# A second buffer for the value pages of a paged attention, fetched one group further ahead

## The chip, the cores and the metric

The kernel runs on one core of a Trainium2 chip. The metric is the time of one execution on the device in microseconds (us), the median of the runs shown.

## The reference

One decoder layer over a prompt of 2048 tokens (with 16 learned tokens in front) and, beside it, one decoding step for 8 sequences with 8192 past tokens each. Each layer has two groups of heads that read the same normed input.

```
xn   = rms_norm(h) ; proj = xn @ w_in            (1024 x 4096)
HGRN2 group (4 heads, state 128 x 128):
   S_t = diag(f_t) S_{t-1} + (1 - f_t) i_t^T ;  o_t = S_t^T q_t
   y_rec = rms_norm(o) * silu(gate)
DiffAttn group (4 heads, two score maps each):
   o = (softmax(Q1 K1^T / 8) - lambda softmax(Q2 K2^T / 8)) V
   y_att = rms_norm(o) * (1 - lambda_init) * silu(gate)
h <- h + concat(y_rec, y_att) @ w_out ; y = rms_norm(h)
```

For the 8 sequences K and V of the past come from a paged cache: 64 pages of keys and 64 of values a sequence, found by a page table. A page is 128 tokens x 512 numbers of float32, 256 KB. All 512 + 512 pages are read once, 268 MB.

## The kernel before

**Two phases.** The first phase does the prompt's attention, 16 tiles of 128 tokens. The second phase does the prompt's HGRN2 recurrence and the output projection, again 16 tiles (t = 0 to 15), then a tail for the last 16 tokens and the 8 new ones. The decoding step's attention over its pages is spread over both phases, 16 key pages and 16 value pages a tile. In the code the second phase's tiles count on: it = t + 16, NT = 16. g is the group of four tiles that makes one sequence's scores; tiles 0, 4, 8 and 12 of the second phase are *opening* tiles, which also do one sequence's softmax. The others are called *ordinary* here. The values lag the keys by four tiles.

**Pages in a tile.** VectorE takes the keys, in 8 slots s = 0 to 7 of two pages: a product with the query (L1551) and a sum (L1556). They are called K0 to K7. The keys have two buffers, `Kt[:, s % 2]`. TensorE takes the values, in 4 groups of four pages, s = 0, 2, 4, 6 (`value_quad`, L559), called V0, V2, V4, V6. A prime (V0') means the next tile's. In the second phase all the values go through one place, `Vt`, of four pages: a group's load starts when the group ahead of it has been multiplied.

**The tile's own work.** A tile of the recurrence goes through 8 levels, l = 0 to 7. At each level TensorE makes a product (L1016 for level 0, L1021 for the others), for which it waits until VectorE has scaled the level's operands (L1993, L1994); VectorE then copies the product's masked part (L2437, L2443) and prepares the next level (L2001, L2002). Beside the levels each engine has other work written between them (`beside_level` on TensorE: halves of the input projection, L807 and L826, quarters of the output projection, L938, and V2, V4, V6). In an ordinary tile VectorE does K0 ahead of the levels, K1 to K6 at levels 1 to 6, and K7 behind the state's update (L2029). In an opening tile K1 comes ahead of the levels, K2 to K6 at levels 2 to 6. TensorE does V0 ahead of the levels; V2 at level 0, V4 at level 4 (opening: 3), V6 at level 7. Then come a transpose (L1030), the tile's output (L1037, L1038), for which the last masked copy must be done, and the state product (L1043); the next tile's projections (L826) follow.

**The queue.** SyncE issues the loads of keys and values of the second phase, in an order written by hand in `late_slots`; an issue waits for its buffer, and all behind it wait too. Ahead of the pages it must read their numbers into registers (`page_numbers`, eight at a time). The prompt's turned x of a later tile is loaded by it too (`turned_x`, L2378). All page loads are issued at the same line, L2303, in `page_pair`. GpSimd issues other loads and stores.

Of the kernel before, what the change touches and what calls it, by code (L numbers as in the profile page):

```python
# [8 lines left out]
BF16 = mybir.dt.bfloat16  # L9
# [6 lines left out]
D = 1024  # L16
DC = D // P
G = 512
H = 4
NT = 16  # L20
# [4 lines left out]
HC = 2 * H  # L25
# [68 lines left out]
def head_before(t, h, n=1):  # L94
    q = t * H + h - n
    return (q // H, q % H) if q >= 0 else None


class Rounds:
# [39 lines left out]
ONE_ON = 1  # L139
# [15 lines left out]
def after(value, free):  # L155

    return value + free


def need(eng, sem, value):  # L160

    if isinstance(value, int) and value <= 0:
        return
    eng.wait_ge(sem, value)


def build(nc, x_prompt, x_sample, cache_k, cache_v, state_hgrn, page_table, meta_tokens, norm_w, w_in, w_out,
# [8 lines left out]
    vc = cache_v[0].rearrange("g t h d -> g t (h d)")  # L176
# [14 lines left out]
    with ExitStack() as ctx:  # L191
# [3 lines left out]
        def sem(name):  # L195
            return ctx.enter_context(nc.semaphore(name))
# [23 lines left out]
        U = sb("U", [P, D])  # L220
# [11 lines left out]
        Vt = sb("Vt", [P, 2, 2, G])  # L232
        qb = sb("qb", [P, G])
        sc = sb("sc", [P, 2, NPG + 1, HC])
        pst = sb("pst", [P, 16 * HC])
# [11 lines left out]
        PTs = sb("PTs", [P, 2, G])  # L247
# [60 lines left out]
        qPX = PTs[:, 0, H * TR:2 * H * TR].rearrange("p (h t) -> p h t", h=H)  # L308
        fX = PTs[:, 0, 2 * H * TR:3 * H * TR].rearrange("p (h t) -> p h t", h=H)
        kX = Pflat[:, 3 * G:4 * G]  # L310
        kmX = [PTs[:, 1, :], tmpD[:, :]]
        tail_place = [Vt, Kt] + [W[:, n, 4 * u:4 * u + 4, :].rearrange("p (a c) n -> p a c n", a=2) for n in (0, 3, 2) for u in range(2)]
        SX = W[:, 1, :, :].rearrange("p c n -> p (c n)").rearrange("p (s v) -> p s v", v=P)
# [6 lines left out]
        PD = ctx.enter_context(nc.psum_tensor("PD", [P, G], F32))  # L320
# [18 lines left out]
        k_st = sem("k_st"); v_st = sem("v_st")  # L339
        dve = sem("dve")  # L340
        k_load = [sem("k_load0"), sem("k_load1")]; v_load = [sem("v_load0"), sem("v_load1")]
        va_load = [sem("va_load0"), sem("va_load1")]
        k_used = sem("k_used"); v_used = sem("v_used"); pst_ready = sem("pst_ready"); t_load = [sem(f"t_load{n}") for n in range(8)]
        d_om = sem("d_om"); d_cmb = sem("d_cmb"); d_mx = sem("d_mx"); d_row = sem("d_row"); d_mxT = sem("d_mxT"); d_mxd = sem("d_mxd")
# [42 lines left out]
        def _(pe):  # L387
# [153 lines left out]
            def value_quad(it, s, g):  # L541

                if g == 0:
                    return
                if s == 0:
                    pe.wait_ge(pst_ready, it + (-3))
                if g < 8:
                    ring = Vt
                    for half in range(2):
                        if g < 4:  # L550
                            pe.wait_ge(va_load[half], (it * 4 + (s // 2 + 1 - 16)) * 32)
                        else:
                            pe.wait_ge(v_load[half], (it * 4 + (s // 2 + 1 - 64)) * 32)
                else:
                    q = 4 * (it - 2 * NT) + s // 2
                    ring = tail_place[q % 8]
                    pe.wait_ge(t_load[q % 8], 64 * (q // 8 + 1))
                for j in range(4):
                    mm = pe.matmul(PD[32 * j:32 * j + HC, :], pst[:, (2 * s + j) * HC:(2 * s + j + 1) * HC], ring[:, j // 2, j % 2, :],  # L559
                                   start=False, stop=False, skip_group_check=True)  # L560
                mm.then_inc(v_used, 1)

# [121 lines left out]
            for c in range(DC):  # L684
                mm = pe.transpose(Pw[:, c * TR:(c + 1) * TR], U[0:TR, c * P:(c + 1) * P], ident[0:TR, 0:TR])
# [5 lines left out]
            for i, b in enumerate(FIRST):  # L691
# [6 lines left out]
                for c in range(DC):  # L698
                    for j in range(4):
                        mm = pe.matmul(bank[32 * j:32 * j + TR, 0:P], xTt[:, c, :], W[:, b, c, j * P:(j + 1) * P],  # L700
                                       start=(c == 0), stop=(c == DC - 1))
                mm.then_inc(full, 1)
                for c in range(DC):
                    mm = pe.matmul(PS[:, b, :], xT[:, c, :], W[:, b, c, :], start=(c == 0), stop=(c == DC - 1))  # L704
# [4 lines left out]
            for h in range(H):  # L709
                mm = pe.transpose(Pw[:, h * TR:(h + 1) * TR], oh[0:TR, h * P:(h + 1) * P], ident[0:TR, 0:TR])  # L710
            mm.then_inc(pw_full, 1)
            fill_pw(("qTX", 0))
            for h in range(H):
                mm = pe.transpose(Pw[:, h * TR:(h + 1) * TR], qX[0:TR, h * P:(h + 1) * P], ident[0:TR, 0:TR])
# [44 lines left out]
            for a in range(4):  # L759
                for h in range(H):  # L760
                    mm = pe.matmul(PS[32 * h:32 * h + 32, a, :], QzT[:, h, :], KT[:, h, a * G:(a + 1) * G], start=True, stop=True)
# [3 lines left out]
            for b in range(5):  # L765
                n = NB + b
                fill_pw(("tl", b))
                pe.wait_ge(tl_exp, (1, 1, 2, 2, 3)[b])
                if b < 4:
                    for u in range(4):  # L770
                        mm = pe.transpose(Pw[:, u * P:(u + 1) * P], Ptl[:, b * G + u * P:b * G + (u + 1) * P], ident[:, :])
                else:
                    mm = pe.transpose(Pw[0:16, 0:P], Ptl[:, KEYS:KEYS + 16], ident[:, :])
# [8 lines left out]
            for h in range(H):  # L782
                mm = pe.matmul(Pw[0:16, h * P:(h + 1) * P], selh[:, h, :], tlo, start=True, stop=True)
# [274 lines left out]
            n = NT  # L1058
# [8 lines left out]
            for l in range(5):  # L1067
# [4 lines left out]
                for h in range(H):  # L1072
                    a = slice(h * TR, h * TR + 16)
                    lhs, rhs = (kT[:, a], qT[:, a]) if l == 0 else (Xl[l % 2][:, a], Xl[l % 2][:, a])
                    mm = pe.matmul(PS[0:16, 2 + l % 2, h * 16:(h + 1) * 16], lhs, rhs, start=True, stop=True)
# [12 lines left out]
            for h in range(H):  # L1088
                mm = pe.transpose(PT[0:TR, 1, h * P:(h + 1) * P], kT[:, h * TR:(h + 1) * TR], ident[:, :])
            mm.then_inc(t_pe, 1)  # L1090
            for b in range(NS):
# [3 lines left out]
                for h in range(H):  # L1095
                    a = slice(h * P, (h + 1) * P)
                    mm = pe.matmul(PS[:, 2 + b % 2, a], kmX[b % 2][0:TR, a], ib[0:TR, a], start=True, stop=True)
# [5 lines left out]
            for h in range(H):  # L1103
                a = slice(h * P, (h + 1) * P)
                mm = pe.matmul(PS[:, 0, a], kd[0:16, a], ib[0:16, a], start=True, stop=True)
# [3 lines left out]
            for h in range(H):  # L1109
                a = slice(h * P, (h + 1) * P)  # L1110
                pe.matmul(PO[0:TR, a], AX[0:16, h, :], ib[0:16, a], start=True, stop=False)
                pe.matmul(PO[0:TR, a], qPX[:, h, :], S_[:, a], start=False, stop=False)
                for b in range(NS):
                    mm = pe.matmul(PO[0:TR, a], QM[:, h, b * TR:(b + 1) * TR], SX[:, b * H + h, :], start=False, stop=(b == NS - 1))
# [19 lines left out]
        def _(act):  # L1134
# [244 lines left out]
            tail_out(2)  # L1379
            tail_out(3)  # L1380
            tail_out(4)
            squares_b = PTs[:, :, :].rearrange("p a n -> p (a n)")
            xT_flat = flat(xT[:, :, :])

            def d_exponent(k):
# [85 lines left out]
            n = NT  # L1471
# [822 lines left out]
        def _(sp):  # L2294
            def page_numbers(index, count):
                _, numbers = nc.values_load_multi_w_load_instructions(
                    pages[:, bass.ds(index, count)], engines=[mybir.EngineType.SP], min_val=0, max_val=kc.shape[0] - 1)
                return numbers

            def page_pair(cache, dst, pair, s, free, uses):  # L2300
                need(sp, free, uses)
                for u, page in enumerate(pair):
                    sp.dma_start(dst[:, u, :], cache[bass.ds(page, 1), :, :].rearrange("a t n -> t (a n)")).then_inc(s, 16)  # L2303
# [12 lines left out]
            def key_pair(it, s, pair):  # L2316
                page_pair(kc, Kt[:, s % 2], pair, k_load[s % 2], k_used, after(8 * it + (s - 1), TWO_FREE))

            def value_pairs(it, s, four):
                for half in range(2):  # L2320
                    page_pair(vc, Vt[:, half], four[2 * half:2 * half + 2], v_load[half], v_used, after(4 * (it - 4) + s // 2, ONE_ON))

            def late_slots(t, keys, values):

                it = t + NT
                key_pair(it, 0, keys[0:2])
                value_pairs(it, 0, values[0:4])
                key_pair(it, 1, keys[2:4])
                more_keys = page_numbers(16 * it + 8, 8)
                key_pair(it, 2, keys[4:6])  # L2330
                more_values = page_numbers(16 * (it - 4) + 8, 8)
                value_pairs(it, 2, values[4:8])
                key_pair(it, 3, keys[6:8])
                value_pairs(it, 4, more_values[0:4])
                key_pair(it, 4, more_keys[0:2])
                keys = page_numbers(16 * (it + 1), 8) if t + 1 < NT else None
                key_pair(it, 5, more_keys[2:4])
                values = page_numbers(16 * (it - 3), 8) if t + 1 < NT else None
                key_pair(it, 6, more_keys[4:6])
                value_pairs(it, 6, more_values[4:8])  # L2340
                key_pair(it, 7, more_keys[6:8])
                if t + 2 <= NT:
                    turned_x(t + 2)
                return keys, values

            load_tail(sp, xbuf, ax_in)
            load_x(sp, x0, ax0_in, 0)
# [20 lines left out]
            def turned_x(t):  # L2368

                if t == 0:  # L2370
                    sp.wait_ge(a_xn, NT + 1)
                    sp.wait_ge(xt_st, 16 * (NT + 1))
                elif t == 1:
                    sp.wait_ge(pj_full, pj.done((3, NT - 1)))
                else:
                    sp.wait_ge(proj, counted(t - 2, 2))
                if t < NT:
                    sp.dma_start(xB[t % 2].rearrange("p c t -> p (c t)"), xT_dram[t]).then_inc(x_in[t % 2], 16)  # L2378
                elif t == NT:
                    sp.dma_start(xbuf[:, 0:DC * TR], xT_dram[NT, :, 0:DC * TR]).then_inc(x_in[0], 16)  # L2380
# [2 lines left out]
            slots(NT - 1, ORDER_K, lambda: turned_x(1), 5)  # L2383

            keys, values = page_numbers(16 * NT, 8), page_numbers(16 * (NT - 4), 8)
            for t in range(NT):
                keys, values = late_slots(t, keys, values)

            sp.wait_ge(v_used, after(4 * 28, ONE_ON))
            tail_quad(sp, mybir.EngineType.SP, 0)  # L2390
# [90 lines left out]
```

## Time and profile before

| | |
|---|---|
| median of 3 runs | 2131.88 us (2128.11 to 2133.78) |
| the profiled execution | 2132.21 us, its span 2130.6 us |
| TensorE matmul busy | 1948.0 us (91%) |
| VectorE busy | 1610.8 us (76%) |
| ScalarE, GpSimd busy | 513.6 us (24%), 229.9 us (11%) |
| mean granted TensorE clock | 0.952 |
| moved by DMA | 356.66 MB, 167 GB/s on average |
| TensorE's waits for value pages, whole span | 25.5 us, 10 times |

In the profile PE is TensorE, DVE is VectorE, ACT is ScalarE, POOL is GpSimd, and SPq the queue of SyncE. L12 is line 12 of the kernel. The second phase's tile 0 begins near 1092 us, tile 1 near 1152; an ordinary tile takes 54.8 us.

### The profile page before, as it was taken

What the parts mean: (1) busy time and instruction counts of PE and PEld (TensorE: products, weight loads), DVE (VectorE), ACT (ScalarE), POOL (GpSimd) and SP (SyncE); (2) the same over time, 40 slices, a digit from 0 to 9 for tenths busy, and PEclk for the clock granted to TensorE, in tenths of its full rate; (3) what the DMA queues carried; (4) which work ended last, traced back from release to release, by engine and by line L of the source; (5) the groups of instructions that cost most, each with busy time, mean ns of one, the idle gap of its engine ahead of it and who ended that gap; (6) DMA issues with size and microseconds to landing.
All of it is one profiled execution on the core that took longest, in us unless ns stands there. A gap on an engine that the chain in (4) does not pass through costs nothing.

```text
span 2130.6 us, 33601 instructions
## 1 busy us (share of the span) xinstructions
PE 1948.0 (91%) x10618; PEld 1224.7 (57%) x10618; DVE 1610.8 (76%) x3464; ACT 513.6 (24%) x1274; POOL 229.9 (11%) x443
## 2 busy tenths in 40 slices
PE   7899999998998988988885999999999999999987
PEld 4445445544444444545664777677767776677543
DVE  3588777776777777777667788888888887888853
ACT  1233233333333433433310111111111111111110
POOL 1000122211111101111040000000000000000020
PEclk9899999989899999999987999999999999999978
DMA  6354466635344324365255555466536554555574
GB/s 233 104 173 144 153 213 205 195 111 165 130 149 153 130 83 144 121 220 195 102 174 181 183 188 172 164 193 192 187 123 191 193 185 161 180 192 175 186 230 123
DMA packets 165766, 356.66 MB, mean 167 GB/s; under 512 B 21040, under 2 KB 25920, under 8 KB 165600
## 3 DMA queue, kind: packets, MB, share of 16 engines
q1 hardware_dynamic: 131536, 240.41, 34.8%
q0 software_dynamic: 34064, 114.19, 16.3%
q8 instruction: 86, 1.41, 0.3%
q14 instruction: 80, 0.66, 0.1%
HBM read 322.52 MB, written 32.00 MB: 166 GB/s over the span
## 4 chain that ended last, share of the span: by engine, by line
PE 71%; DVE 18%; issue 5%; DMA 3%; ACT 2%; SPq 1%; POOLq 0%; POOL 0%; DVEq 0%; ACTq 0%
PE PT L421 15%; PE PS L826 9%; PE PS L807 9%; PE PS L938 8%; PE PD L559 5%; PE PS L503 5%; PE PO L527 4%; DVE sc L1556 3%; DVE Kt L1551 3%; PE PT L512 2%; DMA Vt<-in_cache_v_dram 2%; PE PS L1021 2%; DVE negm L1572 2%; PE PS L704 1%; PE PO L1037 1%
## 5 line engine op out<-in xcount | busy, mean ns | idle before, releaser
L421 PE MATMUL PT<-W,xT 128*128 128x512 f32 x960 | 443.5, 611 | 1.3 <-ACT xT L1157 1.3
L1551 DVE TENSOR_TENSOR Kt<-Kt,qb 128x1024 f32<-128x1024 f32 x256 | 312.1, 1219 | 14.5 <-DMA Kt<-in_cache_k_dram 14.2
L1556 DVE TENSOR_REDUCE sc<-Kt 128x16 f32<-128x1024 f32 x256 | 312.0, 1219 | 8.0
L421 PEld LDWEIGHTS PT<-W,xT 128*128 128x128 f32 x960 | 182.0, 198 | 199.3 <-issue 197.2
L938 PE MATMUL PS<-region 128*128 128x512 f32 x512 | 230.7, 593 | 0.5 <-ACT region L1402 0.5
L1194 ACT ACTIVATE Pr<-PS,negm 128x512 f32<-128x512 f32 (+7 forms) x192 | 165.2, 864 | 172.1 <-DVE negm L1570 154.3
L527 PE MATMUL PO<-region,PTs 128*128 128x128 f32 x1088 | 150.3, 290 | 27.1 <-issue 26.5
L527 PEld LDWEIGHTS PO<-region,PTs 128*128 128x128 f32 x1088 | 138.8, 201 | 45.9 <-issue 34.4
L1572 DVE TENSOR_REDUCE negm<-PS 128x1 f32<-128x640 f32 (+3 forms) x64 | 65.3, 1021 | 127.0 <-PE PS L503 127.0
L503 PE MATMUL PS<-region,Q 64*128 64x512 f32 (+3 forms) x640 | 146.9, 570 | 8.1 <-ACT Pr L1194 8.1
L559 PE MATMUL PD<-Vt,pst 128*8 128x512 f32 x912 | 125.8, 624 | 25.5 <-DMA Vt<-in_cache_v_dram 25.5
L807 PE MATMUL PS<-W,normw 128*128 128x256 f32 x496 | 148.6, 381 | 0.0
L938 PEld LDWEIGHTS PS<-region 128*128 128x128 f32 x512 | 92.4, 190 | 92.5 <-issue 91.8
L2160 POOL DMA_DIRECT2D Vt<-in_cache_v_dram x192 | 103.2, 537 | 375.3 <-PE PD L559 301.2
L1211 ACT ACTIVATE PTs<-PT 128x512 f32<-128x512 f32 (+3 forms) x160 | 85.1, 532 | 217.0 <-PE PT L512 216.8
L512 PEld LDWEIGHTS PT<-ident,Pr 128*128 128x128 f32 x544 | 63.0, 145 | 115.9 <-issue 102.9
L1570 DVE TENSOR_REDUCE negm<-PS 128x1 f32<-128x1024 f32 (+7 forms) x128 | 103.5, 850 | 26.8 <-PE PS L503 26.0
L512 PE MATMUL PT<-ident,Pr 128*128 128x128 f32 x544 | 95.7, 293 | 20.4 <-DVE Pr L1603 17.3
L826 PE MATMUL PS<-normw,W 128*128 128x128 f32 x960 | 112.2, 275 | 0.0
L826 PEld LDWEIGHTS PS<-normw,W 128*128 128x128 f32 x960 | 109.6, 192 | 0.9 <-issue 0.8
L807 PEld LDWEIGHTS PS<-W,normw 128*128 128x128 f32 x496 | 95.3, 192 | 13.3
L503 PEld LDWEIGHTS PS<-region,Q 64*128 64x128 f32 x640 | 54.8, 189 | 51.7 <-issue 35.8
(405 smaller groups left out, 2641.5 us busy)
## 6 DMA issues: line engine op xcount, KB each, us to landing
Kt<-in_cache_k_dram SPq DMA_DIRECT2D x512, 256.0 KB, 3.1
Vt<-in_cache_v_dram SPq DMA_DIRECT2D x264, 256.0 KB, 3.7
Vt<-in_cache_v_dram POOLq DMA_DIRECT2D x192, 256.0 KB, 4.3
W<-in_w_in_dram SPq DMA_DIRECT2D x4, 2048.0 KB, 18.9
xT_scratch<-xT POOLq DMA_DIRECT2D x16, 512.0 KB, 6.5
W<-in_w_in_dram POOLq DMA_DIRECT2D x4, 2048.0 KB, 10.4
region<-in_x_prompt_dram POOLq DMA_DIRECT2D x16, 448.0 KB, 4.1
out_dram<-region POOLq DMA_DIRECT2D x16, 448.0 KB, 3.4
```

Of the source, the lines that this page charges most:

```text
L421: mm = pe.matmul(Pj, xT[:, c, :], W[:, b, c, :], start=(c == 0), stop=(c == DC - 1))
L503: mm = pe.matmul(PS[:, 2 * s + a, 0:n], Q[rows, h, :], KT[rows, h, first + o:first + o + n], start=not ends, stop=True, skip_group_check=ends)
L512: mm = pe.transpose(Pw[:, u:u + P], Pr[:, PLACE[t, h, c][0], o + u:o + u + P], ident[:, :])
L527: mm = pe.matmul(PO[:, h * P:(h + 1) * P], PTs[:, n % 2, u * P:(u + 1) * P], V[:, k + u, h * P:(h + 1) * P], start=(k + u == 0), stop=(k + ...
L559: mm = pe.matmul(PD[32 * j:32 * j + HC, :], pst[:, (2 * s + j) * HC:(2 * s + j + 1) * HC], ring[:, j // 2, j % 2, :], start=False, stop=Fa ...
L807: mm = pe.matmul(PS[:, ROWS_BANK[b], a], rowsx, W[:, b, c, a], start=(c == 0 and a.start == 0), stop=(c == DC - 1), skip_group_check=True)
L826: mm = pe.matmul(PS[:, TURNED_BANK[b], h * P:(h + 1) * P], W[:, b, c, h * P:(h + 1) * P], x[:, c, :], start=(c == 0), stop=(c == DC - 1))
L938: mm = pe.matmul(PS[0:rows, b, :], yTs[:, c, 0:rows], Wo[:, c, b * G:(b + 1) * G], start=(c == 0), stop=(c == DC - 1))
L1194: act.activation(Pr[:, PLACE[t, h, c][s], 0:w], pair(s, w), ACT.Exp, bias=negm[:, h % 2, c, s:s + 1], accum_out=total).then_inc(p_done, 1)
L1551: link(ve.tensor_tensor(kp, kp, qb[:, :].unsqueeze(1).to_broadcast([P, 2, G]), ALU.mult))
L1556: ve.tensor_reduce(sc[:, g % 2, bass.ds(r16, 2), :].rearrange("p a c -> p (a c)"), kp.rearrange("p a (c d) -> p (a c) d", d=64), X, ALU.ad ...
L1572: link(ve.tensor_reduce(m, pair(s, w), X, ALU.max, negate=True))
```

## The change

The second phase's values get a second place of four pages, `second`, put together from tiles that are free there: both halves of `U`, half of `PTs`, and `kX`. From tile 1 on V2 and V6 go there and V0 and V4 into `Vt`. A group may then be loaded when the group two ahead of it has been multiplied. SyncE's list is written anew so that each value issue fetches the group that comes one later: where V2 was issued V4 now is, and so on, and the next tile's V0 stands between K5 and K6, where behind K6 the same tile's V6 stood. The next tile's K0, V2 and K1 are issued at the end of a tile. The two reads of page numbers between K4 and K6 change places. Tile 0 keeps its list, and adds V0', K0', V2' (when the state has been updated) and K1'. The place for ScalarE's throwaway squares becomes half of `PTs`, as BF16, since the other half now holds a page.

```diff
+def in_second(t, s):
+    return t > 0 and s % 4 == 2
+def of_ring(t, s):
+    if in_second(t, s):
+        return 2 * (t - 1) + s // 4
+    return s // 2 if t == 0 else 4 + 2 * (t - 1) + s // 4
...
+        second = [U[:, 0:G], U[:, G:D], PTs[:, 0, :], kX]
...
+        w_load = [sem("w_load0"), sem("w_load1")]
...
-                    ring = Vt
+                    ring = [Vt[:, j // 2, j % 2, :] for j in range(4)]
...
+                        elif in_second(it - NT, s):
+                            ring = second
+                            pe.wait_ge(w_load[half], (of_ring(it - NT, s) + 1) * 32)
                         else:
-                            pe.wait_ge(v_load[half], (it * 4 + (s // 2 + 1 - 64)) * 32)
+                            pe.wait_ge(v_load[half], (of_ring(it - NT, s) + 1) * 32)
...
-            squares_b = PTs[:, :, :].rearrange("p a n -> p (a n)")
+            squares_b = PTs[:, 1, :].bitcast(BF16)
...
             def value_pairs(it, s, four):
-                for half in range(2):
-                    page_pair(vc, Vt[:, half], four[2 * half:2 * half + 2], v_load[half], v_used, after(4 * (it - 4) + s // 2, ONE_ON))
+                before = 1 if (it, s) in ((NT, 0), (NT, 2), (NT, 4), (NT, 6), (NT + 1, 0)) else 2
+                used = after(4 * (it - 4) + s // 2 + 1 - before, ONE_ON)
+                for u, page in enumerate(four):
+                    need(sp, v_used, used)
+                    if in_second(it - NT, s):
+                        dst, done = second[u], w_load[u // 2]
+                    else:
+                        dst, done = Vt[:, u // 2, u % 2, :], v_load[u // 2]
+                    sp.dma_start(dst, vc[bass.ds(page, 1), :, :].rearrange("a t n -> t (a n)")).then_inc(done, 16)
...
+            def first_slots(keys, values):
...
                 key_pair(it, 7, more_keys[6:8])
-                if t + 2 <= NT:
+                turned_x(2)
+                value_pairs(it + 1, 0, values[0:4])
+                key_pair(it + 1, 0, keys[0:2])
+                sp.wait_ge(s_upd, after(1, ONE_ON))
+                value_pairs(it + 1, 2, values[4:8])
+                key_pair(it + 1, 1, keys[2:4])
+                return keys
+
+            def late_slots(t, keys):
+
+                it = t + NT
+                last = t + 1 == NT
+                more_keys = page_numbers(16 * it + 8, 8)
+                key_pair(it, 2, keys[4:6])
+                more_values = page_numbers(16 * (it - 4) + 8, 8)
+                value_pairs(it, 4, more_values[0:4])
+                key_pair(it, 3, keys[6:8])
+                value_pairs(it, 6, more_values[4:8])
+                key_pair(it, 4, more_keys[0:2])
+                values = None if last else page_numbers(16 * (it - 3), 8)
+                key_pair(it, 5, more_keys[2:4])
+                keys = None if last else page_numbers(16 * (it + 1), 8)
+                if not last:
+                    value_pairs(it + 1, 0, values[0:4])
+                key_pair(it, 6, more_keys[4:6])
+                key_pair(it, 7, more_keys[6:8])
+                if not last:
                     turned_x(t + 2)
-                return keys, values
+                    key_pair(it + 1, 0, keys[0:2])
+                    value_pairs(it + 1, 2, values[4:8])
+                    key_pair(it + 1, 1, keys[2:4])
+                return keys
```

## Rows read from the trace of the kernel before

**Rows 1.** Windows: stretch, then busy us (instructions) of each engine, clock, DMA share, GB/s.

```profile
core 0: us, PE busy (x) PEld busy (x) DVE busy (x) ACT busy (x) POOL busy (x), PEclk, DMA share, GB/s
...
1315.00:1380.00 65.00, 61.02 (x349) 42.59 (x349) 53.16 (x121) 7.45 (x19) 2.63 (x5) 0.97 0.50 162
1380.00:1544.00 164.00, 163.97 (x984) 122.50 (x983) 140.26 (x315) 22.07 (x59) 7.89 (x15) 1.00 0.58 185
```

**Rows 2.** TensorE's waits, 1170 to 2110 us: total, times, longest.

```profile
PE PD L559 <- DMA Vt<-in_cache_v_dram: 12.2, 4, 7.3
```

**Rows 3.** Timeline of TensorE, tiles 4, 8, 12, V2: start, length, operation, [idle before].

```profile
1348.33 1.04 PE L559 MATMUL PD<-Vt,pst 128*8 128x512 f32 x8 [1.05 <-DMA Vt<-in_cache_v_dram]
...
1579.01 1.04 PE L559 MATMUL PD<-Vt,pst 128*8 128x512 f32 x8 [1.78 <-DMA Vt<-in_cache_v_dram]
...
1810.92 1.30 PE L559 MATMUL PD<-Vt,pst 128*8 128x512 f32 x8 [2.15 <-DMA Vt<-in_cache_v_dram]
```

**Rows 4.** Chain of waits, tile 2: start, length, what (V4, level 7, output).

```profile
1245.88 0.98 PE PD L559 x8
...
1254.81 0.44 PE PS L1021 x4
...
1256.82 0.49 PE PO L1037 x2
```

**Rows 5.** Timeline of VectorE, tile 2: K6, level 7's operand, last masked copy.

```profile
1250.49 1.22 DVE L1551 TENSOR_TENSOR Kt<-Kt,qb 128x1024 f32<-128x1024 f32 x1
...
1253.21 0.42 DVE L1994 TENSOR_TENSOR Pr<-region 128x256 f32<-128x256 f32 x1
...
1256.34 0.43 DVE L2443 COPY_PREDICATED Pr<-Pr,PS 128x256 f32<-128x256 uint32 x1
```

**Rows 6.** Timeline of SyncE's queue, tile 2: K5, K6, V6, K7 issued.

```profile
1240.88 0.86 SPq L2303 DMA_DIRECT2D Kt<-in_cache_k_dram  x2
...
1246.31 0.86 SPq L2303 DMA_DIRECT2D Kt<-in_cache_k_dram  x2
1247.36 0.85 SPq L2303 DMA_DIRECT2D Vt<-in_cache_v_dram  x2
...
1249.41 0.85 SPq L2303 DMA_DIRECT2D Kt<-in_cache_k_dram  x2
```

**Rows 7.** DMA issues from 1246.2, 1169.1 and 1805.6 us: KB, median us to landing.

```profile
Kt<-in_cache_k_dram SPq DMA_DIRECT2D x2, 256.0 KB, 2.7
...
Kt<-in_cache_k_dram SPq DMA_DIRECT2D x2, 256.0 KB, 4.3
...
Kt<-in_cache_k_dram SPq DMA_DIRECT2D x2, 256.0 KB, 5.5
```

**Rows 8.** Timeline of SyncE's queue, tiles 4 and 12: K6 issued.

```profile
1365.78 0.86 SPq L2303 DMA_DIRECT2D Kt<-in_cache_k_dram  x2
...
1830.06 0.86 SPq L2303 DMA_DIRECT2D Kt<-in_cache_k_dram  x2
```

**Rows 9.** Timeline of VectorE, tiles 4 and 12: product of K6.

```profile
1370.14 1.22 DVE L1551 TENSOR_TENSOR Kt<-Kt,qb 128x1024 f32<-128x1024 f32 x1
...
1833.49 1.22 DVE L1551 TENSOR_TENSOR Kt<-Kt,qb 128x1024 f32<-128x1024 f32 x1
```

**Rows 10.** Windows of 1 us behind V2 of tile 12, columns as in rows 1.

```profile
1812.00:1813.00 1.00, 1.00 (x8) 0.85 (x5) 0.00 (x0) 0.00 (x0) 0.00 (x0) 0.50 0.00 0
...
1814.00:1815.00 1.00, 1.00 (x4) 0.80 (x3) 0.97 (x3) 0.00 (x0) 0.00 (x0) 0.50 1.01 389
```

**Rows 11.** Timeline of VectorE, tile 1: K0, masked copy of level 1, last masked copy.

```profile
1155.67 1.22 DVE L1551 TENSOR_TENSOR Kt<-Kt,qb 128x1024 f32<-128x1024 f32 x1
...
1175.82 0.15 DVE L2437 COPY mpart<-ident 128x1 f32<-128x1 f32 x1 [5.38 <-PE PS L1021]
...
1201.30 0.43 DVE L2443 COPY_PREDICATED Pr<-Pr,PS 128x256 f32<-128x256 uint32 x1
```

**Rows 12.** Timeline of SyncE's queue, around tile 1: V0, then K4 to K6.

```profile
1148.68 2.55 SPq L2303 DMA_DIRECT2D Vt<-in_cache_v_dram  x4
...
1180.41 11.72 SPq L2303 DMA_DIRECT2D Kt<-in_cache_k_dram  x6
```

More of the change, by code:

```diff
@@ L551, in value_quad @@
                             pe.wait_ge(va_load[half], (it * 4 + (s // 2 + 1 - 16)) * 32)
+                        elif in_second(it - NT, s):
+                            ring = second
+                            pe.wait_ge(w_load[half], (of_ring(it - NT, s) + 1) * 32)
                         else:
-                            pe.wait_ge(v_load[half], (it * 4 + (s // 2 + 1 - 64)) * 32)
+                            pe.wait_ge(v_load[half], (of_ring(it - NT, s) + 1) * 32)
                 else:
                     q = 4 * (it - 2 * NT) + s // 2
-                    ring = tail_place[q % 8]
+                    ring = [tail_place[q % 8][:, j // 2, j % 2, :] for j in range(4)]
                     pe.wait_ge(t_load[q % 8], 64 * (q // 8 + 1))
                 for j in range(4):
-                    mm = pe.matmul(PD[32 * j:32 * j + HC, :], pst[:, (2 * s + j) * HC:(2 * s + j + 1) * HC], ring[:, j // 2, j % 2, :],
+                    mm = pe.matmul(PD[32 * j:32 * j + HC, :], pst[:, (2 * s + j) * HC:(2 * s + j + 1) * HC], ring[j],
                                    start=False, stop=False, skip_group_check=True)
@@ L2319, in value_pairs @@
             def value_pairs(it, s, four):
-                for half in range(2):
-                    page_pair(vc, Vt[:, half], four[2 * half:2 * half + 2], v_load[half], v_used, after(4 * (it - 4) + s // 2, ONE_ON))
-            def late_slots(t, keys, values):
-                it = t + NT
+                before = 1 if (it, s) in ((NT, 0), (NT, 2), (NT, 4), (NT, 6), (NT + 1, 0)) else 2
[8 more added lines that the diff above has]
+            def first_slots(keys, values):
+                it = NT
                 key_pair(it, 0, keys[0:2])
@@ L2335, in late_slots @@
                 key_pair(it, 4, more_keys[0:2])
-                keys = page_numbers(16 * (it + 1), 8) if t + 1 < NT else None
+                keys = page_numbers(16 * (it + 1), 8)
                 key_pair(it, 5, more_keys[2:4])
-                values = page_numbers(16 * (it - 3), 8) if t + 1 < NT else None
+                values = page_numbers(16 * (it - 3), 8)
                 key_pair(it, 6, more_keys[4:6])
@@ L2385, in _ @@
             keys, values = page_numbers(16 * NT, 8), page_numbers(16 * (NT - 4), 8)
-            for t in range(NT):
-                keys, values = late_slots(t, keys, values)
+            keys = first_slots(keys, values)
+            for t in range(1, NT):
+                keys = late_slots(t, keys)
             sp.wait_ge(v_used, after(4 * 28, ONE_ON))
```

## The prediction

> **What bounds the kernel now.** I read the stretches first. The ordinary tiles of the second phase keep TensorE without a gap (163.97 us of 164), at the full clock, and VectorE at 140 of the same 164; in the opening tile 4 TensorE is busy 61 of 65 [rows 1]. Then TensorE's waits: from tile 1 on only four were for value pages, 12.2 us in all [rows 2]. The timeline places three of them in the opening tiles 4, 8 and 12, 1.05, 1.78 and 2.15 us [rows 3]; the longest, the 7.2 that are left, is in tile 1. None is in an ordinary tile. That is all that a second buffer can take away.
>
> Then one ordinary tile, tile 2, on three engines. The chain of waits is pure TensorE, yet it is nearly tied: TensorE starts the output product (L1037) at 1256.82 [rows 4], and VectorE's last masked copy, which it needs, starts at 1256.34 and takes 0.43, so ends at 1256.77 [rows 5]. VectorE runs without a gap from level 2 up to there. VectorE thus has 0.05 us to spare: whatever makes it late behind level 1 makes the tile longer. It needs the seventh key pair, K6, at 1250.49 [rows 5]. SyncE issues K6 at 1246.31 and 1246.83 [rows 6] and the pair lands 2.7 us later [rows 7], the second at 1249.5. The margin is 1.0 us.
>
> **What the change adds: values ahead of K6.** In the old order V6 goes behind K6. In the new one the next tile's V0 goes ahead of K6, behind the second read of page numbers. Two costs.
>
> *Issue.* The reads of page numbers stay two, one ahead of K5 and one ahead of K6, 4.6 us each (K5 ends at 1240.88+0.86, K6 starts at 1246.31 [rows 6]); they only swap. V0' may start when V4 has been read: V4 starts at 1245.88 and takes 0.98 [rows 4], so 1246.86, and some 0.15 for the handover: 1247.0. Four value issues push what follows by 2.05 (first value 1247.36, K7 1249.41 [rows 6]). K6 is then issued at 1249.05 and 1249.57 instead of 1246.31 and 1246.83.
>
> *Transfer.* K6 now has 1 MB ahead of it. The nearest row is K3 of tile 1, a pair straight behind four value pages and nothing else: 4.3 us to landing, against 2.7 for K6 alone [rows 7]. The same pattern in tile 12, with a GpSimd load beside it, took 5.5 [rows 7]. Below, the cost is bounded by 2.7 (the values don't hold it up at all), above by 5.5. I take 4.3, as V0' has no other load beside it. K6 lands at 1249.57+4.3 = 1253.9, against 1250.5 wanted: VectorE stalls 3.4 us, TensorE loses 3.35.
>
> The Trainium skill (DMA: Bandwidth & Descriptors, HWDGE ordering) says that each DMA engine takes the descriptors of SyncE's queue in ring order; the 4.3 against 2.7 agrees. Its fit for one DMA of the GpSimd path (Anatomy of one DMA), 2.0 us and the bytes over 436 GB/s, would estimate 5.6 us from V0's first issue to the end of 1.57 MB, where the row gives 2.57+4.3 = 6.9; by it the stall would be 1.3 us smaller, and the time near 2156. The row is taken.
>
> Ordinary tiles that issue a next V0: 2, 3, 5, 6, 7, 9, 10, 11, 13, 14. The stall can't be caught up: the next tile starts from TensorE's delayed output product, and SyncE's waits are locked to the same tile. **10 x 3.35 = +33.5.** Tile 15 issues no next V0 and reads no numbers, tile 0 keeps its order: 0 each.
>
> **Opening tiles 4, 8, 12.** K6 reaches VectorE 2.05+0.52+4.3 = 6.9 us behind its old first issue. VectorE wants it 4.36 us behind that in tile 4 (1365.78, 1370.14) and 3.43 in tile 12 (1830.06, 1833.49) [rows 8, 9]; mean 3.9, stall 3.0, three times 9.0. The old waits go: TensorE feeds level 1, for which VectorE stands, so they are worth their full length, 1.05+1.78+2.15, and in tile 12 some 0.6 more, as the clock was at half behind the wait [rows 3, 10]: 5.6. **Sum +3.4.**
>
> **Tile 1.** V2 is now issued once tile 0's state update is done, near 1153.5, and is there by 1160. The wait of 7.2 us goes. It isn't worth 7.2: VectorE takes over. It idled 5.38 [rows 11], and its chain to the last masked copy at 1201.30 had no other gap: 5.4. Against it K0: it is now behind V0 (first issue 1148.68, four took 2.55 [rows 12]), so issued to 1151.8, landed 1156.1, wanted 1155.67 [rows 11]: 0.4. K6: last of the group of six that starts at 1180.41 and ends 11.72 later [rows 12], so first issued at 1191.3; wanted 5.85 ahead of 1201.30 (as in tile 2, 1250.49 to 1256.34), at 1195.45; stall 6.9-4.2 = 2.7. **Sum -2.3.** TensorE's 2.1 us for V0 of tile 1 stay: V0 is issued at the same moment.
>
> **The clock.** TensorE reaches level 7 at 1254.81 [rows 4], VectorE's input for it is ready at 1253.21+0.33 [rows 5]: margin 1.2, so it now idles 2.2 us at that place and some tenths twice behind it. Behind the wait of 2.15 us in tile 12 the granted clock was 0.50 (1.2 GHz) for the slices from 1812 to 1815 [rows 10], and the value group took 1.30; behind that of 1.78 in tile 8 the group took 1.04, as ever [rows 3]. Three us at half clock hold back at most 1.6; since TensorE then waits for VectorE once more, I take 1.2. Half of 12 further tiles: **+7**. Ends: 0, and all 12 at 1.6, 19.
>
> **What costs nothing.** Every K other than K6 and tile 1's K0 is where it was, or earlier: K4 no longer waits behind V4's release, K7 is issued at 1250 and wanted 10 us later, K0' and K1' follow VectorE. The three new places for pages (U, half of PTs, kX) lie idle in those tiles. The squares written as BF16 are one ScalarE operation a tile that nothing waits for, at most a few tenths in the tail. Four other semaphore waits of TensorE are met long before.
>
> **The sum.** 33.5+3.4-2.3+7 = +41.6, on the profiled execution's own time: 2132.2 (span 2130.6 and 1.6 around it) gives 2173.8. The median of the runs shown is 2131.9, 0.3 lower, so 2174 stands. Ends: landing at 2.7 takes 1.6 from each of 14 tiles and the clock term goes: 41.6-22.4-7 = +12, 2144. Landing at 5.5 adds 1.2 x 14 and the clock 12: +70, 2202.
>
> **Rivals.** *The key pair isn't held up* (0.08). If K6's data passed the values' data and the 1.0 us margin covered the rest, only gains stay: 5.4-0.4 in tile 1 and 5.6 in the opening tiles, 10.6 us: 2122. For it: the chain blames value pages for those waits, and nothing else. Against: all pairs issued behind values landed at 4.3 or later, and the issue alone slips 2.7 us, past the margin of 1.0. It decides where K6 lands less than 1 us later than now. The Trainium skill's best practice of double-buffering (Trainium Kernel Development and Optimization) would have it come out this way; the four waits of 12.2 us agree that a single buffer stalls, the ten ordinary tiles have no such wait to cure.
>
> *It evens out* (0.05). Stalls of 0.8 to 1.1 us a tile, 14 of them, against the gains of 10.6: within 0.3%, 2126 to 2138. It wants K6 back at 2.7 to landing and V0' issued as soon as the numbers are read, as if V4 were read by 1246.3; the rows say 1246.86.
>
> *K6 and what follows is much later* (0.07). With K7 and the next x behind it in the queue, K6 shares the engines with 1 MB more, so it lands at 5.5 or later, and every tile takes the half clock: 2202 and above. For it: with more traffic around, pairs took 5.5. Against: the queue behind a pair ought not to delay it.
>
> *Forecast* (0.80): K6 2 to 4.5 us late in each tile, 2144 to 2202.
>
> **How the numbers follow.** Most likely 2174. The range 2145 to 2202 leaves out the first two rivals and the top, 2 in 10. 0.3% is 6.4 us, about what a measurement of this kernel can tell from no change. Faster by more 0.08, within 0.05, slower by more 0.87.
>
> **What the profile after would show.** Right: TensorE's waits for Vt gone but for 1.5 us in tile 0 and 2.1 at the start of tile 1; a new wait of VectorE's key product (L1551) for a DMA, about 3.4 us, once a tile, 14 times; a wait of TensorE's level product (L1021) for VectorE, 2 us in ordinary tiles; ordinary tiles 58 us long instead of 54.8; SyncE issuing K6 2.7 us later within the tile. Wrong: no wait of L1551 for a DMA (then the first rival), or the new wait at another key pair. What would upset it: page numbers read faster than 4.6 us, or key pairs passing values in the DMA engines.

## The result and the profile after

The changed kernel takes 2193.07 us (median of 4 runs, 2187.68 to 2197.38) against 2132.83 (4 runs, 2128.11 to 2136.08): ratio 1.0283, 95% interval 1.0251 to 1.0314. It is 60 us slower. The forecast was 2174, in a range of 2145 to 2202. The profiled execution after has a span of 2195.8 us at a mean granted clock of 0.941 of full speed, before 2130.6 at 0.952.

In the changed file the same lines stand 14 to 17 further down: the key product L1551 is L1568, the value group L559 is L576, the level group L1021 is L1038, the value issues are L2345, the key issues L2320.

VectorE's waits from 1095 to 2170 us (total, times, longest) have a line of the key product that was not there before:

```profile
DVE Kt L1568 <- DMA Kt<-in_cache_k_dram: 57.2, 14, 5.2
```

Fourteen waits for a key pair, one in each of the tiles 1 to 14. TensorE's waits from 1170 us on, where [rows 2] stood:

```profile
PE PS L1038 <- DVE Pr L2011: 57.5, 15, 6.8
```

Nearly all of it is level 7's product, in the ordinary tiles 3.3 us on average (2.40 to 4.25). No wait for a value page is left in that stretch, so the second buffer did what it can do: V2 of tile 4, which waited 1.05 us in [rows 3], now starts without an idle stretch ahead of it.

```profile
1355.24 1.04 PE L576 MATMUL PD<-Vt,pst 128*8 128x512 f32 x8
```

What took its place is best seen in tile 2. The timeline of SyncE's queue, answering to [rows 6]: K5, then V0 of the next tile, K6 and K7 in one run of four, then x.

```profile
1242.63 0.86 SPq L2320 DMA_DIRECT2D Kt<-in_cache_k_dram  x2
1248.81 1.89 SPq L2345 DMA_DIRECT2D Vt<-in_cache_v_dram  x4
1250.88 2.25 SPq L2320 DMA_DIRECT2D Kt<-in_cache_k_dram  x4
1253.18 0.48 SPq L2431 DMA_DIRECT2D xbuf<-xT_scratch  x1
```

K6's first page is issued 2.07 us behind the first value page. VectorE's timeline in the same tile ([rows 5]): it ends a masked copy at 1252.34, and then stands for K6.

```profile
1251.91 0.42 DVE L2497 COPY_PREDICATED Pr<-Pr,PS 128x256 f32<-128x256 uint32 x1
1257.52 1.22 DVE L1568 TENSOR_TENSOR Kt<-Kt,qb 128x1024 f32<-128x1024 f32 x1 [5.18 <-DMA Kt<-in_cache_k_dram]
...
1260.24 0.42 DVE L2011 TENSOR_TENSOR Pr<-region 128x256 f32<-128x256 f32 x1
```

The chain of waits ([rows 4]), which was pure TensorE there, runs from the value group V4 over the issues to K6's second page, through VectorE and back:

```profile
1247.63 1.02 PE PD L576 x8
1248.66 0.04 SPq L2345
...
1250.88 0.33 SPq L2320
...
1251.42 6.07 DMA Kt<-in_cache_k_dram
1257.52 1.24 DVE Kt L1568
...
1260.81 1.19 PE PS L1038 x4
...
1264.87 0.43 PE PO L1054 x2
```

The level group takes 1.19 us, where its timeline row before has 0.61. The windows of 1 us (columns as in [rows 1]) say why: the granted clock falls while TensorE stands (4.25 us here), and is at 0.50, 1.2 GHz, for the work behind the stall.

```profile
1258.00:1259.00 1.00, 0.00 (x0) 0.00 (x0) 0.97 (x2) 0.00 (x0) 0.00 (x0) 1.00 0.27 107
1259.00:1260.00 1.00, 0.00 (x0) 0.00 (x0) 1.00 (x2) 0.00 (x0) 0.00 (x0) 0.60 0.05 20
1260.00:1261.00 1.00, 0.19 (x1) 0.22 (x2) 1.00 (x3) 0.00 (x0) 0.00 (x0) 0.50 0.00 0
...
1265.00:1266.00 1.00, 1.00 (x7) 1.00 (x7) 0.00 (x0) 0.51 (x1) 0.00 (x0) 0.50 0.86 178
```

Three ordinary tiles (5 to 7), which took 164 us with TensorE gapless [rows 1], take 179, and TensorE idles 10 of them:

```profile
1397.00:1576.00 179.00, 168.90 (x989) 124.95 (x988) 140.58 (x315) 22.61 (x63) 7.90 (x15) 0.97 0.54 172
```

**The tiles' account.** A tile's length is the distance between two state updates in VectorE's timeline. Tiles 1 to 15 take 854.97 us in sum before and 914.91 after, 59.9 more: the ten ordinary tiles +50.4, the openings 4, 8 and 12 +10.9, tile 1 -1.4, tile 15 nothing. (The two profiled spans differ by 65.2; 3.1 of the rest lies ahead of tile 1 and 2.1 behind tile 15, in work that the change hardly touches. The start of tile 1 also moved between 1150.1 and 1155.4 from kernel to kernel below, so the sums of tiles are used instead of spans. They come from one profiled execution of each kernel.)

### The profile page after: what moved, and what is told of

Same layout as the page of the kernel before. It is cut to its first block, busy times and chain, and to the rows that moved or that the text cites. A ratio compares the mean times of both kernels' runs of the same rounds, so it can differ in the third digit from the quotient of the medians.

```text
span 2195.8 us, 33602 instructions
## 1 busy us (share of the span) xinstructions
PE 1972.6 (90%) x10618; PEld 1238.5 (56%) x10618; DVE 1612.5 (73%) x3464; ACT 513.9 (23%) x1274; POOL 228.9 (10%) x443
## 4 chain that ended last, share of the span: by engine, by line
PE 67%; DVE 17%; issue 6%; DMA 5%; SPq 3%; ACT 2%; POOLq 0%; POOL 0%; DVEq 0%; ACTq 0%
PE PT L435 15%; PE PS L824 9%; PE PS L843 9%; PE PD L576 5%; PE PS L955 4%; PE PS L517 4%; PE PO L541 4%; DMA Kt<-in_cache_k_dram 4%; DVE Kt L1568 3%; DVE sc L1573 3%; PE PT L526 2%; PE PS L1038 2%; DVE negm L1589 2%; PE PS L721 1%; DMA Vt<-in_cache_v_dram 1%
## 5 line engine op out<-in xcount | busy, mean ns | idle before, releaser
L1568 DVE TENSOR_TENSOR Kt<-Kt,qb 128x1024 f32<-128x1024 f32 x256 | 312.2, 1219 | 74.5 <-DMA Kt<-in_cache_k_dram 74.4
L1038 PE MATMUL PS<-Pr 128*128 128x128 f32 x256 | 49.7, 323 | 64.9 <-DVE Pr L2011 64.9
L576 PE MATMUL PD<-Vt,pst 128*8 128x512 f32 x672 | 93.1, 626 | 14.1 <-DMA Vt<-in_cache_v_dram 14.1
```

The costliest lines, as they stand in the source:

```text
L1568: link(ve.tensor_tensor(kp, kp, qb[:, :].unsqueeze(1).to_broadcast([P, 2, G]), ALU.mult))
```

## The experiments

Each kernel was timed beside the kernel before on the same chip; a ratio is to that one. All but the second are edits of the changed kernel.

**K6 ahead of the values.** The whole change stays, and one line moves:

```diff
+                key_pair(it, 6, more_keys[4:6])
                 if not last:
                     value_pairs(it + 1, 0, values[0:4])
-                key_pair(it, 6, more_keys[4:6])
```

> The changed kernel with K6 issued ahead of the next tile's V0 instead of behind it, nothing else. If K6 behind the values is the whole loss: no wait of the key product (L1568) for a DMA (57.2 us, 14 times in the changed kernel), ordinary tiles back at 54.8 us, and only the gains of the second buffer left, 10.6 us: about 2122 us, 0.5% under the kernel before. If the second buffer or the rest of the new list costs something of its own: at or above 2133 us.

2124.03 us (2118.07 to 2128.3, 12 runs), ratio 0.9945 (0.9926 to 0.9963). No key product waits for a DMA. All ten ordinary tiles are back at 54.77, tile 1 is 47.19 long (52.80 before) and the three openings 191.5 in sum (199.6 before). The order of one pair is worth the whole loss, and with K6 in front the second buffer is a gain of 0.55%. The change carries both.

**One buffer, V6 ahead of K6.** The reverse test, on the kernel before: only two lines swapped, no second buffer.

```diff
-                key_pair(it, 6, more_keys[4:6])
                 value_pairs(it, 6, more_values[4:8])
+                key_pair(it, 6, more_keys[4:6])
```

> The kernel before, with one buffer, and only V6 issued ahead of K6 instead of behind it, in all 16 tiles. If the order alone makes the loss: a wait of the key product for a DMA of about 4 us in 14 to 16 tiles, and 2190 to 2200 us. If the loss needs the second buffer or what else was moved: no such waits and about 2133 us.

2207.59 us (2199.16 to 2208.72, 4 runs), ratio 1.0333 (1.0294 to 1.0371). The order alone makes the same wait:

```profile
DVE Kt L1551 <- DMA Kt<-in_cache_k_dram: 63.0, 16, 5.0
```

Sixteen times 3.9 us; tiles 0 and 15 have it too, as V6 exists in every tile. It came out above the 2190 to 2200 expected. Some of that is the comparison: the kernel before took 2137.27 beside it, where the expectation started from 2133. The rest is time beyond the stalls: tiles 1 to 15 are 73.4 us longer than before, and 59.2 us of stalls lie in them. The run Filled below shows what such time is in the changed kernel.

**K7 and x held back.** Values stay ahead of K6, but SyncE waits for K6 to land before it issues anything more. This tells whether the traffic behind K6 slows it.

```diff
                 key_pair(it, 6, more_keys[4:6])
+                if not last:
+                    sp.wait_ge(k_load[0], (4 * it + 4) * 32)
                 key_pair(it, 7, more_keys[6:8])
```

> The changed kernel, but SyncE waits until K6 has landed before it issues K7, and the turned x behind it (tiles 1 to 14). This tells why K6 takes 5 to 6 us to land where 4.3 was expected. If what is queued behind K6 takes a share of the engines from it: the stalls fall from 4.1 to 3.1 us each, by 10 to 15 us in all, and the time to about 2178. If only what is ahead counts: stalls of 4.1 us as before and 2193 us.

2181.66 us (2177.48 to 2186.43, 4 runs), ratio 1.0215 (1.0178 to 1.0251). The waits for key pairs:

```profile
DVE Kt L1568 <- DMA Kt<-in_cache_k_dram: 51.5, 14, 4.4
```

5.7 us less than 57.2, 0.4 a tile, where 1.0 a tile was expected if the traffic behind K6 counts. So what stands behind K6 does matter, though far less than what stands ahead. The time came down by more than the stalls, tiles 1 to 15 by 8.2 us in sum and the ratio by 0.7%; what is beyond the stalls was not taken apart.

**A quarter of the values.** V0 of the next tile is issued in the same place, four transfers as before, but each loads 128 of a page's 512 columns. The value products of that group therefore read old data in the rest.

```diff
-                    value_pairs(it + 1, 0, values[0:4])
+                    value_pairs(it + 1, 0, values[0:4], P)
```

> The changed kernel, with only the first quarter (128 of 512 columns) of each of the four pages of the next tile's V0 loaded, in tiles 1 to 14; the rest of these pages is left out. The four issues stay, their data falls from 1 MB to 0.25 MB. Issue part: K6 is issued 2.7 us late, less the margin of 1.0: stalls of 1.7 to 2.0 us remain if the data ahead makes the rest (2.2 of 4.1), and the time is near 2158. If the issues alone make the stall: 4 us stay and 2193. If the data alone does: under 1 us, near 2135.

2153.53 us (2150.32 to 2161.25, 4 runs), ratio 1.0099 (1.0061 to 1.0137).

```profile
DVE Kt L1568 <- DMA Kt<-in_cache_k_dram: 25.0, 14, 2.4
```

With three quarters of V0's bytes gone and the issues left, 1.8 of the 4.1 us a tile stay. The issue slip (less K6's margin) and the transfer share the stall nearly evenly.

**Half of the values ahead.** Two page transfers of V0 ahead of K6, two behind it, all bytes loaded.

```diff
-                    value_pairs(it + 1, 0, values[0:4])
+                    value_pairs(it + 1, 0, values[0:4], (0, 1))
                 key_pair(it, 6, more_keys[4:6])
+                if not last:
+                    value_pairs(it + 1, 0, values[0:4], (2, 3))
```

> Two of the four page transfers of V0' stand ahead of K6, the other two behind it; all else is as in the changed kernel. If K6 is late by what stands ahead of it in SyncE's queue, page by page, the wait of VectorE for K6 falls from 4.1 us to about half, 1.5 to 2.5 us a tile, TensorE's clock loss with it to a few tenths, and the kernel takes about 2158 us (2150 to 2168). If the traffic behind K6 (two value pages, K7 and x) matters as much as what is ahead, the wait stays at 3 us or more and the time at 2175 or more. If the mere presence of one value page ahead is enough to hold K6 (a rival), nothing moves from 2193.

2159.02 us (2155.77 to 2163.44, 4 runs), ratio 1.0106 (1.0076 to 1.0135). The wait is 32.2 us in tiles 1 to 14, 2.3 a tile. With none ahead no wait, with two 2.3, with four 4.1: it grows with the pages ahead. It is not in proportion to them: the first two take 3.3 us (2.3, and K6's margin of 1.0 that they use up) and the next two 1.8. With the first comes the wait until V4 has been read. What the two value pages now behind K6 add was not separated.

**Filled.** TensorE gets products that nobody reads, three in ordinary tiles and six in the openings (each product is two instructions in the profile, so three are the x6 below), ahead of its wait for the level-7 rows, so that it doesn't idle while K6 is late. This takes the clock's share out of the loss and leaves the stall.

```diff
+                    if l == 7 and 1 <= t <= NT - 2:
+                        for c in range(6 if opening else 3):
+                            pe.matmul(PT[:, 1, :], Wo[:, c, 0:P], Wo[:, c, 0:G], start=True, stop=True)
```

> The changed kernel, with TensorE given products that nobody reads, into an unused half of a PSUM tile, ahead of its wait for the level-7 rows in tiles 1 to 14: three of 512 columns in ordinary tiles, six in the opening ones, so that it idles less while K6 is late. The wait of VectorE for K6 should stay at 57 us in all. If the lowered clock behind the stall costs what was read from the tiles (about 8 us over the ordinary tiles and a few in the openings), the granted clock stays up and the kernel takes 2181 to 2188 us. If the clock is lowered for another reason, or costs nothing, the time stays at 2193; if the added products only push TensorE's later work back, it is above that.

2179.65 us (2172.53 to 2180.85, 5 runs), ratio 1.0193 (1.0167 to 1.0219), against 1.0283: 0.9% of the time comes back although more work is done. VectorE waits nearly as long as ever, and the level group takes 0.71 us, near the 0.61 of before and not the 1.19 of after. Waits of VectorE, then tile 2 on TensorE:

```profile
DVE Kt L1571 <- DMA Kt<-in_cache_k_dram: 55.3, 14, 5.1
```

```profile
1251.35 2.74 PE L1030 MATMUL PT<-region 128*128 128x512 f32 x6
1254.48 0.71 PE L1041 MATMUL PS<-Pr 128*128 128x128 f32 x4 [0.39 <-DVE Pr L2014]
```

**Both last key pairs in front.** K6 and K7 ahead of V0.

```diff
-                if not last:
-                    value_pairs(it + 1, 0, values[0:4])
                 key_pair(it, 6, more_keys[4:6])
                 key_pair(it, 7, more_keys[6:8])
                 if not last:
+                    value_pairs(it + 1, 0, values[0:4])
                     turned_x(t + 2)
```

> K6 and K7 both ahead of V0', x behind V0': the changed kernel with both last key pairs of a tile in front. Without a wait for K6 or K7 it is bound by TensorE in ordinary tiles as with K6 alone in front, so 2122 us (2118 to 2127), 0.994 to 0.996 of the kernel before. If V0' is needed earlier than it then lands (it goes out about 1.9 us later), TensorE waits for Vt again and the time rises by up to 2 us in each of 14 tiles, at most 2150; if K6's margin of 1 us in the opening tiles was still short, it is a little faster than K6 alone in front.

2123.0 us (2119.36 to 2129.03, 6 runs), ratio 0.9938 (0.9915 to 0.9961), level with K6 alone in front. The key product waits once for a pair, 0.5 us in tile 1. TensorE doesn't wait for V0 in the later tiles, so V0 had time to spare; with K6 in time nothing on SyncE's queue holds an ordinary tile any more.

## Why the prediction came out as it did

The direction, the mechanism and the place were as forecast, and the median lies 19 us above the likeliest value, inside the range. Two terms were too small, the landing of K6 and the clock, and larger gains hid a part of that. The signs it named were there: 14 waits of the key product, and TensorE's old waits in this phase gone but for 1.4 us in tile 0 and 2.1 at the start of tile 1. But ordinary tiles are 59.8 us long instead of 58, and TensorE stands 3.3 us at level 7 instead of 2. By the forecast's own terms, in us; "measured" takes the waits of the trace after and the tile sums, and for what the second buffer gives, K6 ahead of the values against before.

| term | forecast | measured |
|---|---|---|
| stall, ten ordinary tiles | +33.5 (3.35 each) | +42.3 (4.2 each) |
| stall, tiles 4, 8, 12 | +9.0 | +11.5 |
| stall, tile 1 | +2.7 | +3.4 |
| old waits of tiles 4, 8, 12 | -5.6 | -8.1 |
| V2 and K0 of tile 1 | -5.0 | -5.6 |
| clock (measured: all that is beyond the stalls) | +7 | +16.4 |
| sum | +41.6 | +59.9 |

**The issue slip was right.** K6's first page goes out 2.07 us behind the first value page (2.05 forecast), and V0 itself 0.16 us behind the end of V4's group (1248.81, and 1247.63 + 1.02), where 0.15 was taken.

**The landing was mis-sized, and in us it is the largest miss: 57.2 of stalls instead of 45.2.** The forecast counted from K6's second issue to the landing 4.3 us, the median of the two pages of K3 in [rows 7]. But a pair is there only when its later page is. Asked for one page at a time, that same pair of the kernel before took (first page, second page):

```profile
Kt<-in_cache_k_dram SPq DMA_DIRECT2D x1, 256.0 KB, 4.0
...
Kt<-in_cache_k_dram SPq DMA_DIRECT2D x1, 256.0 KB, 4.7
```

4.7 should have stood in the sum. In tile 2 after, K6's two pages took

```profile
Kt<-in_cache_k_dram SPq DMA_DIRECT2D x1, 256.0 KB, 4.2
...
Kt<-in_cache_k_dram SPq DMA_DIRECT2D x1, 256.0 KB, 6.1
```

Over the 14 tiles the second page took 4.2 to 6.1, mean 5.16; with K7 and x held back 4.2 to 5.3, mean 4.79; with a quarter of the values 2.7 to 3.1, mean 2.87. So of the 0.86 us missed, 0.4 is the median taken for the later page and 0.4 is traffic *behind* K6 (a difference of two means whose tiles overlap). From V0's first issue to the key product that is 7.8 us on average instead of 6.9, and the stall grows by the same 0.9.

A nearer row than K3 of tile 1 stood in the kernel before, in tile after tile: K7 there is issued straight behind V6's four pages, with an x behind it, as K6 is in the new order with K7 and x behind it. Its pair in tile 2 (issued at 1249.41) took, as the median of its two pages,

```profile
Kt<-in_cache_k_dram SPq DMA_DIRECT2D x2, 256.0 KB, 5.2
```

and its later page 4.4 to 5.9 over tiles 2 to 13, mean 5.2. Put in place of the 4.3, this gives a stall of 4.3 us in an ordinary tile, where 4.2 was measured.

The third rival rested on just this sharing. It was right that sharing exists and wrong in its size: the forecast's "the queue behind a pair ought not to delay it" does not hold, but it delays by tenths and not by microseconds.

The Trainium skill (DMA: Bandwidth & Descriptors, HWDGE ordering), cited ahead for descriptors taken in ring order, says in the same place that data descriptors carry no barrier, so that a later one may finish before an earlier one. The trace after agrees. In tile 2 K7's first page, issued within 1 us behind K6's second (1251.42), took

```profile
Kt<-in_cache_k_dram SPq DMA_DIRECT2D x1, 256.0 KB, 4.6
```

and so was there by 1257.1 at the latest, ahead of K6's second page (1251.42 + 6.07 = 1257.49). Being issued first did not make it land first.

**The clock was mis-sized the most in proportion, 16.4 us instead of 7.** The forecast took 1.2 us in half of 12 tiles, with 19 us as its upper end. Against K6 ahead of the values, the tiles after are 73.7 us longer and the stalls make 57.2 of it; 16.4 is left, 8.1 in the ordinary tiles, 7.5 in the three openings, 0.8 in tile 1. With the products that nobody reads the same account is 58.7 and 55.3, so 3.4 is left: 13.1 of the 16.4 us go when TensorE no longer stands and the granted clock stays up, so they are the clock's; of the last 3.4 the cause was not looked for. More tiles were hit than the half that was taken: level 7's group took 1.19 or 1.20 us in seven of the ten ordinary tiles and in all three openings, and 0.68, 0.68 and 0.89 in tiles 6, 11 and 13. The openings are the larger miss, 7.5 us in three tiles where 1.2 us a tile was the price of a slow one: TensorE stands longest there, 6.06, 6.75 and 6.77 us at level 7 of tiles 4, 8 and 12.

```profile
1390.15 1.19 PE L1038 MATMUL PS<-Pr 128*128 128x128 f32 x4 [6.06 <-DVE Pr L2011]
```

**The old waits were worth more than their length in two of three openings.** The openings gained 8.1 us instead of 5.6: tile 4 1.86 (its wait was 1.05 us), tile 8 1.62 (1.78) and tile 12 4.61 (2.15, and 0.6 forecast for the clock). The forecast looked at the clock behind the waits of tiles 8 and 12 only; but the kernel before also has TensorE at the half clock at the end of tile 4, behind a wait of 2.59 us at level 7:

```profile
1373.43 0.68 PE L1021 MATMUL PS<-Pr 128*128 128x128 f32 x4 [2.59 <-DVE Pr L1994]
```

```profile
1374.00:1375.00 1.00, 1.00 (x9) 0.12 (x8) 0.97 (x3) 0.00 (x0) 0.00 (x0) 0.84 1.04 406
1375.00:1376.00 1.00, 0.82 (x6) 0.48 (x3) 0.90 (x5) 0.00 (x0) 0.00 (x0) 0.50 0.99 379
```

With K6 ahead of the values, and so without the wait for V2, TensorE has the same wait of 2.59 there, and the clock stays at 1.00 in every window of 1 us from 1368 to 1377, among them:

```profile
1368.70 0.68 PE L1038 MATMUL PS<-Pr 128*128 128x128 f32 x4 [2.59 <-DVE Pr L2011]
```

```profile
1371.00:1372.00 1.00, 0.69 (x6) 0.45 (x5) 0.90 (x4) 0.51 (x1) 0.00 (x0) 1.00 0.92 242
```

Why the one wait lowers the clock and its twin does not stays open; no run was made for it.

**Tile 1** gained 5.6 where 5.0 was forecast. The 0.4 us for a late K0 didn't come: VectorE takes K0's product right behind the state update, without an idle stretch. The stall for K6 in that tile was 3.41 us, against 2.7.

**The rivals.** That K6 isn't held up, 2122 us, is close to what the kernel does once K6 is ahead of the values: 2124, so that rival failed on the order alone. The nearness of the two times flatters the account of the gains, as the kernel before took 2137.27 beside that run and not 2132: in tile sums the gains are 13.7 us instead of 10.6. "It evens out" had nothing for it; even a quarter of the bytes leaves 1.8 us a tile.

## What to carry to other kernels

A second buffer moves issues as well as waits. In a queue that runs in order, each transfer that is moved forward makes every transfer behind it later by its issue (0.52 us for 256 KB here) and by its bytes, so look for the one behind it with the smallest margin, here 1.0 us, and put that one in front; here this turned +2.8% into -0.5%. Count to the landing of the *last* piece that a wait needs, not to the median of its pieces, and take its price from a row with the same traffic ahead *and* behind. And where TensorE stands several microseconds once a tile, add what the lowered clock takes from the work behind the stall: here at least 13.1 us beside 57.2 of stalls.

## What was not expected of the hardware

- Work that nobody reads made the kernel faster: three to six idle-time products a tile brought the ratio from 1.0283 to 1.0193, the mean granted clock from 0.941 to 0.957, with the stalls at 55.3 us beside 57.2.
- Transfers issued behind a pair on the same queue delay its second page: 5.16 us to landing with K7 and x behind it, 4.79 without (means over 14 tiles).
- The two pages of a pair, issued 0.5 us apart, can differ by 1.9 us in their time to landing (4.2 and 6.1 in tile 2), where in the kernel before K6's took 2.5 and 2.8.
